# Late gate groups, squares added on GpSimd, and a last norm shared by three engines in a hybrid layer

### Which function is being tuned?

```python
def rms_norm(x, g):                       # over the 1024 features
    return x * rsqrt(mean(x * x) + EPS) * g

# x: (4, 4096, 1024); 8 heads x 64 attention channels and 512 channels of gated convolution
q, k, v, gate_b, gate_c, x_in = split(rms_norm(x, g_mix) @ w_in)
attn = dilated_window_attention(q, k, v, rel_bias)   # 3 patterns: (128,1) (512,4) (2048,16)
conv = gate_b * causal_dwconv3(gate_c * x_in, w_short_conv)
x = x + concat(rms_norm(attn, g_attn_out), rms_norm(conv, g_conv_out)) @ w_out
x = x + cross_attention(rms_norm(x, g_xattn), rms_norm(mem, g_mem))   # 4 heads, 256 memory tokens
up = causal_dwconv3(rms_norm(x, g_ffn) @ w_up, w_ffn_conv) + b_ffn_conv   # 2 x 2816 columns
x = x + (silu(up_gate) * up_val) @ w_down
return rms_norm(x, g_final)
```

### Which lines change?

Three of the 60 gate groups are taken out of the rounds and put behind them; the other fillers are spread over all 52 rounds, with three rounds taking two where eleven did. The order of the output projection of the first block changes with them: all eight convolution halves are placed before or beside the first attention halves, and the attention half waits chunk by chunk. Weights of the last channel chunk get buffers and a semaphore of their own. The order of the weight loads on GpSimd's queue and of the residual loads (xres) on SyncE's changes; the first residual load is split, its first 12 columns behind all gate groups. In cross-attention's norm (blocks 2 to 4) GpSimd adds the upper four chunks of squares to the lower four, so TensorE sums four; in the feed-forward's norm (blocks 0 to 3) it does so twice, so TensorE sums two. In the last block of the final norm ScalarE multiplies three of the eight chunks by the gain, GpSimd multiplies these by the reciprocal root, VectorE does the other five, and the stores are eight.

```diff
 NCB, CBW = 5, 412
+N_TAIL = 12
 FBW, NFB = 410, 5
 NPAIR, NSLOT = 22, 3
...
 C_GMIX, C_GX, C_GMEM, C_GFFN, C_GFIN, C_GATT, C_GCONV, C_WSC, C_WFC, C_BFC, C_FLAG, C_EPS, C_TINY = \
...
-    FILL_END = N_RD - 5
-    twice = [R for R in range(FILL_END) if group_of[R] is not None and group_of[R][1] != "x" and not group_of[R][2]]
-    twice = twice[0:N_BCX - 2 - FILL_END]
-    fill_of, left_ = {}, bcx_items[2:]
-    for R in range(FILL_END):
+    N_LATE = 3
+    n_fill = N_BCX - 2 - N_LATE
+    twice = [R for R in range(N_RD) if group_of[R] is None][0:n_fill - N_RD]
+    fill_of, left_ = {}, bcx_items[2:N_BCX - N_LATE]
+    for R in range(N_RD):
         take_ = 1 + (R in twice)
         fill_of[R], left_ = left_[0:take_], left_[take_:]
     assert not left_
     prod_at, taps_at = {}, {}
-    for oc, j in conv_units:
...
-    bank_turn = [F_BANK[1], F_BANK[0]] + S_BANK[1:4] + [O_BANK[1], O_BANK[0]] + S_BANK[0:1]
-    bank_no["ost", 0, 0] = F_BANK[0]
+    bank_turn = S_BANK[1:4] + [F_BANK[0], O_BANK[1], O_BANK[0], F_BANK[1]] + S_BANK[0:1]
+    bank_no["ost", 0, 0] = F_BANK[bcx_no[fill_of[R_ST][-1]] % 2]
     for key in (("ost", 0, 1), ("ost", 1, 0)):
         bank_no[key] = S_BANK[0]
...
                     place(("dn", j, hd - 1))
-            if 2 <= j + 1 < NEB:
-                place(("xst", j + 1))
+                if hd == 2 and 2 <= j + 1 < NEB:
+                    place(("xst", j + 1))
         if j == 0:
             place(("dn", 0, 3))
         else:
@@ -476,7 +485,7 @@
                 place(("xo", j - 1, oc))
                 if oc == 0 and j < NEB:
                     place(("dn", j, 3))
-                if oc == 3 and j >= 2:
+                if oc == 6 and j >= 2:
                     place(("fst", j - 2))
     for q, j in up_items:
...
-        pe.wait_ge(s_mx, 2)
+        bcx(*bcx_items[-3])
+        bcx(*bcx_items[-2])
+        pe.wait_ge(s_mx, 1)
+        pe.wait_ge(d_wout, 16)
+        conv_half(0)
+        ostat(0, 1)
+        bcx(*bcx_items[-1])
+        for oc in range(1, 6):
+            conv_half(oc)
         for oc in range(8):
-            b = bank_no["op", 0, oc]
+            half_of(0, 1, oc, bank_no["op", 0, oc]).then_inc(s_og, 1)
+            free[bank_no["op", 0, oc]] = (s_oadd, oc + 1)
+            if oc == 0:
+                ostat(1, 0)
+                conv_half(6)
+            if oc == 1:
+                conv_half(7)
             if oc == 6:
                 ostat(1, 1)
-            if oc == 7:
-                half_of(0, 0, oc, take(b))
-            half_of(0, 1, oc, b).then_inc(s_og, 1)
-            free[b] = (s_oadd, oc + 1)
...
-            pe.wait_ge(s_xsq, j + 1)
             b = bank_no["xst", j]
-            sums(b, sq2, 8, EB[j][1], s_xst)
+            if j < 2:
+                pe.wait_ge(s_xsq, j + 1)
+                sums(b, sq2, 8, EB[j][1], s_xst)
+            else:
+                pe.wait_ge(s_xq, j - 1)
+                sums(b, sq2, 4, EB[j][1], s_xst)
             free[b] = (s_xln, j + 1)
...
-            sums(b, sqf3, 8, n, s_fst)
+            if j == NFB - 1:
+                pe.wait_ge(s_fsq, j + 1)
+                sums(b, sqf3, 8, n, s_fst)
+            else:
+                pe.wait_ge(s_fq, 2 * j + 2)
+                sums(b, sqf3, 2, n, s_fst)
             free[b] = (s_fln, j + 1)
...
-                act.wait_ge(s_cv1, N_CV)
+                act.wait_ge(s_cv1, cv_no[3, min(j + 1, NCB - 1)])
+                if j == 1:
+                    act.wait_ge(s_u1, N_CV)
             if j >= 1 and m != 3:
                 act.wait_ge(s_ost, m - 1)
-            a.activation(out=sqo3[half][:, :, 0:n], in_=mix3[half][:, :, e0:e0 + n], func=AF.Square).then_inc(s_osq, 1)
+            a.activation(out=(sqo_c0 if m == 0 else sqo3[half])[:, :, 0:n], in_=mix3[half][:, :, e0:e0 + n], func=AF.Square).then_inc(s_osq, 1)
         def ors(j, half):
...
                 table(R // 13 + 1)
-            if R == N_RD - 4:
+            if R == R_SQ:
                 osq(0, 0)
+            if R == R_ST:
...
         recip_of(N_RD - 1)
+        c_copy(3, NCB - 1)
         act.wait_ge(s_at, N_GR)
         a.activation(out=sqo_a0[:, 3, 0:n0], in_=attnT3[:, 3, 0:n0], func=AF.Square).then_inc(s_osq, 1)
...
+        for oc in Z_POOL:
+            f0, n = fblk[NFB - 1]
+            o = xall3[:, oc, 2 + f0:2 + f0 + n]
+            a.activation(out=o, in_=o, func=AF.Copy, scale=vcol(C_GFIN + oc)).then_inc(s_zg, 1)
...
-            scaled(part, part, 4, (C_GCONV, C_GATT)[half], rso[half][j % 2][:, 0:n]).then_inc(s_mx, 1)
+            for c in range(4):
+                i = v.scalar_tensor_tensor(out=part[:, c, :], in0=part[:, c, :], scalar=vcol((C_GCONV, C_GATT)[half] + c),
+                                           in1=rso[half][j % 2][:, 0:n], op0=ALU.mult, op1=ALU.mult)
+                if c == 3:
+                    i.then_inc(s_mx, 1)
+                elif (j, half) == (0, 1):
+                    i.then_inc(s_mc, 1)
         def finish(R):
...
         def oadd(j, ocs=range(8)):
             e0, n = EB[j]
-            dve.wait_ge(d_xres[j], 16)
             for oc in ocs:
+                dve.wait_ge(d_xres[j], 32 if j == 0 else 16)
                 dve.wait_ge(s_og, 8 * j + oc + 1)
...
+        onorm(0, 0)
         finish(N_RD - 1)
+        for u in taps_at.get(N_RD - 1, []):
+            conv_taps(*u)
+        for R in sorted(prod_at):
+            if R >= N_RD:
+                for u in prod_at[R]:
+                    conv_prod(*u)
+        conv_u(3, NCB - 1)
         onorm(0, 1)
+        conv_taps(3, NCB - 1)
+        conv_prod(3, NCB - 1)
         oadd(0, range(0, 2))
         onorm(1, 0)
...
             if j < NEB:
-                for hd in range(3):
+                for hd in range(2):
                     pnorm(j, hd)
                 if 2 <= j + 1 < NEB:
                     hq_of(j + 1)
+                pnorm(j, 2)
                 pnorm(j, 3)
...
-            for oc in range(8):
+            for oc in range(8) if j < NFB - 1 else Z_DVE:
                 o = xall3[:, oc, 2 + f0:2 + f0 + n]
...
         for i in range(NVST):
             pool.wait_ge(d_vst[i], 16 * (N_TILE // NVST))
         g.dma_start(out=tab[3], in_=tbh[:, 1536 * 3:1536 * 4]).then_inc(d_tab3, 16)
-        for oc in (2, 3):
-            pool.wait_ge(s_bg, bcx_no["B", oc - 2, NCB - 1])
-            load_wb(oc)
+        pool.wait_ge(s_bg, bcx_no["B", 0, NCB - 1])
+        load_wb(2)
+        pool.wait_ge(s_bg, bcx_no["B", 1, NCB - 1])
+        pool.wait_ge(s_qk, hp_bt[1])
+        for i in (1, 2, 0):
+            g.dma_start(out=wb_last[i], in_=w_bcx_d[384:512, 1024 * i:1024 * i + 1024].rearrange("p (a b) -> p a b", a=8)).then_inc(d_wbl, 16)
+        pool.wait_ge(s_av, hp_av[2])
+        g.dma_start(out=w_xqT3, in_=w_xqT_d).then_inc(d_wxq, 16)
         pool.wait_ge(s_bg, bcx_no["B", 2, NCB - 1])
         pool.wait_ge(s_p, hp_bt[2])
         g.dma_start(out=w_out3, in_=w_out_d).then_inc(d_wout, 16)
-        pool.wait_ge(s_av, hp_av[2])
-        g.dma_start(out=w_xqT3, in_=w_xqT_d).then_inc(d_wxq, 16)
         pool.wait_ge(s_av, N_AV)
+        pool.wait_ge(s_oadd, 8)
         g.dma_start(out=w_xo3, in_=w_xo_d).then_inc(d_wxo, 16)
...
+        def squares_added(sq3, h, n, done):
+            g.tensor_tensor(out=sq3[:, 0:h, 0:n], in0=sq3[:, 0:h, 0:n], in1=sq3[:, h:2 * h, 0:n], op=ALU.add).then_inc(done, 1)
         pool.wait_ge(s_og, 8 * NEB)
         pool.wait_ge(s_mx, 2 * NEB)
-        for q in range(NSLOT):
-            load_pair(q)
+        for j in range(NEB + 1):
+            if 2 <= j + 1 < NEB:
+                pool.wait_ge(s_xsq, j + 2)
+                squares_added(sq2, 4, EB[j + 1][1], s_xq)
+            if j == 1:
+                for q in range(NSLOT):
+                    load_pair(q)
+            if j >= 2:
+                pool.wait_ge(s_fsq, j - 1)
+                squares_added(sqf3, 4, fblk[j - 2][1] + 2, s_fq)
+                pool.wait_ge(s_fq, 2 * (j - 2) + 1)
+                squares_added(sqf3, 2, fblk[j - 2][1] + 2, s_fq)
         for i, (q, j) in enumerate(up_items):
             n = fblk[j][1]
...
+        pool.wait_ge(s_zg, len(Z_POOL))
+        for oc in Z_POOL:
+            o = xall3[:, oc, 2 + f0:2 + f0 + n]
+            g.tensor_tensor(out=o, in0=o, in1=rsz[NFB - 1][:, 0:n], op=ALU.mult).then_inc(s_zp, 1)
     @block.sync
...
-        for j, (e0, n) in enumerate(EB):
-            if j == 2:
-                sp.wait_ge(s_ost, 2)
-            sy.dma_start(out=xall3[:, :, e0:e0 + n], in_=xT[:, :, E0 + e0:E0 + e0 + n]).then_inc(d_xres[j], 16)
-        for j, (f0, n) in enumerate(fblk):
+        sp.wait_ge(s_bg, bcx_no["B", 3, NCB - 2])
+        def load_res(j, e0, e1):
+            sy.dma_start(out=xall3[:, :, e0:e1], in_=xT[:, :, E0 + e0:E0 + e1]).then_inc(d_xres[j], 16)
+        load_res(0, N_TAIL, EB[0][1])
+        load_res(1, EB[1][0], EB[2][0])
+        sp.wait_ge(s_bg, N_BCX)
+        load_res(0, 0, N_TAIL)
+        sp.wait_ge(s_ost, 2)
+        load_res(2, EB[2][0], EB[3][0])
```

(81 more changed lines are left out.)

2 lines of the change are left out of this document (removed).

### Where does the old version spend its time?

How to read it: one execution, slowest core, us unless ns; L and a number is a source line. 1 busy time by engine, 2 the same in 40 slices (tenths; PEclk the granted TensorE clock), 3 DMA queues, 4 the chain that set the end, 5 groups by cost and what they waited for, 6 DMA issues and landing times.

```text
span 1078.6 us, 20715 instructions; the slowest of 8 cores (1075.2 to 1078.6 us)
## 1 busy us (share of the span) xinstructions
PE 1014.9 (94%) x7455; PEld 584.0 (54%) x7455; DVE 658.9 (61%) x1172; ACT 562.0 (52%) x844; POOL 145.9 (14%) x167
## 2 busy tenths in 40 slices
PE   2899999899999679999999999999999999999995
PEld 0455567465665546555555555555555555555553
DVE  2575421577777557665565798888888887123334
ACT  3445644667676556345545566666666665012111
POOL 0000010000000000000000144434444435000000
PEclk9999999999999989999999999999999999999998
DMA  9686675813324587030000022222221114802334
GB/s 209 184 222 190 159 122 111 199 31 90 57 64 63 96 199 192 1 60 1 1 1 1 0 40 40 39 41 39 40 39 33 32 37 75 141 2 63 63 63 125
DMA packets 53603, 85.38 MB, mean 79 GB/s; under 512 B 28032, under 2 KB 41472, under 8 KB 51456
## 3 DMA queue, kind: packets, MB, share of 16 engines
q0 software_dynamic: 10320, 35.68, 20.1%
q1 hardware_dynamic: 43184, 48.39, 16.7%
HBM read 107.14 MB, written 12.58 MB: 111 GB/s over the span
## 4 chain that ended last, share of the span: by engine, by line
PE 87%; DVE 4%; ACT 4%; issue 2%; DMA 2%; DVEq 0%; ACTq 0%; SPq 0%
PE psall L525 57%; PE psall L905 14%; PE psall L731 5%; PE psall L651 5%; PE psall L551 5%; PE psall L625 2%; DMA xs<-xb 2%; ACT p L1016 1%; DVE hN L1239 1%; ACT rec L998 1%; DVE p L1330 0%; DVE hf L1222 0%; DVE attnT L1313 0%; DVE xres L1463 0%; DVE t L1263 0%
## 5 line engine op out<-in xcount | busy, mean ns | idle before, releaser
L525 PE MATMUL psall<-hf,wup 128*128 128x412 bf16 (+1 forms) x1760 | 308.3, 336 | 0.3 <-DVE tg L1453 0.3
L525 PEld LDWEIGHTS psall<-hf,wup 128*128 128x128 bf16 x1760 | 170.4, 97 | 137.9 <-issue 0.7
L1563 POOL TENSOR_TENSOR act<-tg,tv 128x410 bf16<-128x410 f32 (+1 forms) x110 | 116.2, 1056 | 313.4 <-ACT tg L1175 313.4
L905 PE MATMUL psall<-act,wdn 128*128 128x410 bf16 (+1 forms) x880 | 155.4, 336 | 0.0
L905 PEld LDWEIGHTS psall<-act,wdn 128*128 128x128 bf16 x880 | 85.8, 97 | 67.8
L1187 ACT ACTIVATE tv<-psall,vecs 128x410 f32<-128x410 f32 (+1 forms) x110 | 76.1, 692 | 64.2 <-PE psall L525 64.2
L1449 DVE SCALAR_TENSOR_TENSOR tv<-psall,vecs,tv 128x410 f32<-128x410 f32 (+1 forms) x110 | 70.7, 643 | 47.2 <-ACT tv L1187 47.2
L1187 ACT ACTIVATE tg<-psall,vecs 128x410 f32<-128x410 f32 (+1 forms) x110 | 76.0, 691 | 38.2 <-PE psall L525 38.2
L525 PE MATMUL psall<-hown,wb 128*128 128x410 bf16 (+1 forms) x480 | 93.5, 341 | 0.9 <-ACT qT L962 0.7
L1481 DVE TENSOR_TENSOR xres<-psall,xres 128x410 f32<-128x410 f32 (+1 forms) x40 | 23.3, 584 | 105.0 <-PE psall L905 105.0
L1199 ACT ACTIVATE sqz<-xres 128x410 bf16<-128x410 f32 (+1 forms) x40 | 21.3, 543 | 126.7 <-DVE xres L1481 126.7
(11 more groups left out here) (139 smaller groups left out, 1341.4 us busy)
## 6 DMA issues: line engine op xcount, KB each, us to landing
wup<-w_up POOLq DMA_DIRECT2D x22, 512.0 KB, 5.2
xs<-xb SPq DMA_DIRECT2D x7, 1536.0 KB, 11.3
yT<-xres SPq DMA_DIRECT2D x16, 410.0 KB, 5.6
wdn<-w_down POOLq DMA_DIRECT2D x8, 704.0 KB, 13.8
xres<-xT SPq DMA_DIRECT2D x3, 1640.0 KB, 22.1
xs<-xb SPq DMA_DIRECT2D x4, 1024.0 KB, 6.3
vscr<-vst SPq DMA_DIRECT2D x32, 128.0 KB, 7.5
V<-vscr SPq DMA_DIRECT2D x8, 512.0 KB, 8.1
```

The source lines that it names most:

```text
L525: m = t.matmul(out, lhsT=lhsT, rhs=rhs, start=i == 0, stop=i == len(pairs) - 1)
L905: x = t.matmul(bank(b, n), lhsT=wdn3[oc][:, q, :], rhs=act_of(j, q)[:, 0:n], start=q == 0, stop=q == NPAIR - 1)
L1563: g.tensor_tensor(out=act_of(j, q)[:, 0:n], in0=tg[i % 3][:, 0:n], in1=tv[i % 3][:, 0:n], op=ALU.mult).then_inc(s_ab, 1)
```

### How long did it take before?

| | before |
|---|---|
| time, median of 3 | 1079.92 us |
| the profiled execution's own time | 1080.12 us |
| its span on the slowest core (all cores: 1075.2 to 1078.6) | 1078.6 us |
| TensorE matmul busy | 1014.9 us (94%) |
| VectorE busy | 658.9 us (61%) |
| ScalarE busy | 562.0 us (52%) |
| GpSimd busy | 145.9 us (14%) |
| of it the 1760 matmuls of the up projection | 308.3 us |
| share of TensorE in the chain that ended last | 87% |
| TensorE busy, 376 to 390 us, at a mean granted clock of 0.76 | 7.66 us |
| TensorE busy, 480 to 625 us, at 1.00 | 143.99 us |
| TensorE busy, 625 to 911 us, at 1.00 | 285.66 us |
| the five residual loads (xres) are issued from | 378.86 us |

### Did it help?

Change in run time: +0.46%.

| | before | after |
|---|---|---|
| time, median (6 runs each) | 1080.89 us | 1085.99 us (1084.18 to 1088.61) |
| ratio to before | 1 | 1.0046, 95% interval 1.0032 to 1.0061 |
| the profiled execution's own time | 1080.12 us | 1087.66 us |
| its span on the slowest core | 1078.6 us | 1086.1 us |

What follows compares the result with a forecast made beforehand. TensorE, 94% busy, was taken to bound the kernel, so a removed matmul saves its own time. Gains of 6.3 (squares), 6 (moved gate groups) and 0.7 us (end) sum to 13 us, so 1067 us; predicted 1067.5, range 1062 to 1073.5.

Steps and rivals of the forecast that it cites:

- the moved gate groups: End of the attention: eight gate groups fill 6.8 us idle and 1.3 us of slow clock, less about 2: 6 us gained.
- The squares: Norms of cross-attention and feed-forward: 12 and 24 matmuls dropped, 36 x 0.175 us, 6.3 us gained.
- GpSimd's additions: Cross-attention and feed-forward norms: additions on an idle GpSimd take about 4 and 6 us a block, sums moved later by about that.
- The end: Last block's final norm and stores: gains little, with the smaller last store 0.7 us.
- The term that was wrong: Tail: VectorE does five of eight products that take 4.53 us together, saving 1.7 us.
- ScalarE's gain products: Tail: three of 0.55 us stand between last square and logarithm, whose idle time covers only 0.57 us.
- The smaller last store: End of the kernel: counted within the small gain of 0.7 us there.
- The strongest rival: Split residual load over 10 us late, cross-attention blocks each wait 2 us for GpSimd's sums: 1083 us; chance of slower 0.05.

### Why was the prediction wrong?

It forecast 1067.5 us (1062 to 1073.5) with a chance of 0.90 for faster. The kernel became 5.0 us slower, from 1080.9 to 1086.0 us. The main cause of the measured outcome is the mixer part, the new places of the gate groups with the order of the output projection and of the loads that goes with them: with that part alone put back as it was the kernel took 1080.98 us, 5.6 us less than with it. Two faults in it are shown, each mended by itself. Their sizes do not add up: the two edits and the end put back gave 3.6, 3.8 and 3.7 us, 11.1 together, against a loss of 5.0, and in the stretches of the median core about 2, 2 and 2.6 us of them are seen. The rest is not assigned: which core is slowest differs from run to run, and the kernel after was timed in six executions and not again beside the edits.

**The step that failed** is the one that priced the moved gate groups: "Eight gate groups, eight matmuls of 0.175 us each, move into this stretch, which I price at 6 us gained". It counted the idle time at the new place, the end of the attention, as gain and took for granted that TensorE, 97% busy in the earlier rounds (132.6 of 137 us from 213 us on, core 0), would get there earlier by the full time of what was taken away. It did not. In those rounds TensorE also waits for VectorE's division of the attention output (12.4 us on core 0 between 190 and 380 us, 5.7 before), and the extra fillers had stood in those gaps. With the change the stretch between the 2nd and the 15th of the 20 logarithms that ScalarE takes of softmax denominators (one for each group of rounds) has ten gate groups fewer, 14 us of matmuls, and is 4.2 us shorter (119.0 to 114.8). The other way round, with the matmuls of eight gate groups done twice in rounds that the change had relieved (11.2 us), they cost 4.2 us there: six of them 0.2 to 0.3 us each, two the full 1.4 us. A high busy share did not mean that TensorE bounded these rounds.

**The first fault: where the doubled rounds went.** Three rounds still take two gate groups, and the change puts them among the first four, which make only scores. The first score to the second logarithm grew from 26.2 to 28.5 us. With only these three moved among the later rounds, the kernel took 1081.92 us, 3.6 us less; 2 us of it are seen in the rounds of each core. The prediction does not mention this line of the diff.

**The second fault: the order behind the last round.** The last rounds did become shorter with the fillers in them, by 5.1 us (51.5 to 46.4); the 4.54 us wait and the slow clock that the prediction wanted to fill lay there. Behind them 5.9 us were given back (8.8 to 14.7 us). The second of the late gate groups takes the bank that VectorE's gate product of the previous unit must free; VectorE does the last division first, so TensorE waited 4.0 us with convolution halves and the sum of the attention squares behind it in its list, and then ran at half clock (0.50 granted, eight matmuls in 2.89 instead of 1.56 us). With three convolution halves and that sum put ahead of it, and nothing else changed, the kernel took 1082.92 us, 3.8 us less, and the wait was 0.89 us. The prediction had treated gate groups as work that is always ready. That there are gate groups behind the last round is not the fault: with all of them inside the rounds the time was 1081.37 us against 1081.92 us, no difference that the intervals allow to claim.

The attention halves took another 3.2 us (72.2 to 75.4), and that is not of this fault, as they take 75.4 us with no late group too. Eight matmuls (one convolution half, one sum of squares), 1.4 us, now stand behind the first attention half instead of ahead of it, and TensorE waits 1.7 us for ScalarE's squares where it waited 0.3; what delays those squares was not looked into.

**What makes the slowest core.** The median core lost 2.6 us (1077.8 in the runs beside the experiments to 1080.4), the slowest 4.9 us (1079.4 to 1084.3). In the profiled execution core 7 took 11.5 us from the 16th to the 17th logarithm, the others 7.2 us. The windows of core 7 (busy us of PE, PEld, DVE, ACT, POOL with instruction counts, granted clock, DMA share, GB/s) and, below, the same windows of core 4:

```profile
core 7: us, PE busy (x) PEld busy (x) DVE busy (x) ACT busy (x) POOL busy (x), PEclk, DMA share, GB/s
350.00:353.00 3.00, 1.31 (x31) 0.99 (x26) 0.51 (x3) 2.29 (x4) 0.00 (x0) 0.70 1.07 164
353.00:356.00 3.00, 3.00 (x18) 1.14 (x17) 0.38 (x1) 0.00 (x0) 0.00 (x0) 0.50 1.06 158
```

```profile
350.00:353.00 3.00, 3.00 (x66) 1.96 (x64) 1.19 (x4) 2.15 (x4) 0.00 (x0) 1.00 1.03 161
353.00:356.00 3.00, 3.00 (x42) 2.02 (x40) 2.47 (x5) 1.63 (x2) 0.00 (x0) 1.00 1.06 169
```

On core 7 TensorE was idle for over half of the window from 350 us; the granted clock was 0.70 there and then 0.50 (the 1.2 GHz level), while core 4, busy all through, kept 1.00. What TensorE waited for is no engine and no data: its timeline names no releaser ("issue"), and core 7 has in this window a packet of instructions that core 4 has not (queue, packets, MB, share of the 16 DMA engines):

```profile
352.55 2.89 PE L534 MATMUL psall<-hown,wbl 128*128 128x410 bf16 x8 [1.69 <-issue]
q8 instruction: 1, 0.02, 1.9%
```

It is 16 KB on queue 8 and landed at 350.96 us; core 4 had its own at 348.07 us, ahead of the same matmuls, and did not wait. In the eight kernels' traces, from the first score to the last attention half, TensorE has 84 waits of over 0.4 us of this kind, and every one ends 1.1 to 1.6 us after such a packet has landed. So TensorE waited for its own next instructions, whose load goes through the same DMA engines as the weights (busy share 1.07 in that window) and lands at another moment on every core; that the full engines delay it is likely and was not tried. Before the change four cores had such a wait, of 0.5 to 1.9 us, at this place too, and the clock there stayed at 1.00 on all eight. On core 7 it cost 4.3 us: 1.7 of waiting, and most of the rest by matmuls at half clock behind it. With the matmuls of eight gate groups done twice all eight cores wait there, 1.9 to 2.7 us, and all take 10.9 to 11.7 us.

The Trainium skill, "TensorE: Matmul & The Clock Gate", section "What's actually happening", says that a gate passes only a part of the clock's pulses while the engine is idle and that activity releases it; by that rule, the trace agrees: both levels are there, and the lower one follows idle time.

**The squares: right in kind, 6.3 us forecast, 3.9 kept.** The 36 matmuls are gone. Cross-attention is 4.7 us shorter and the up projection 0.8 us longer. GpSimd's additions, forecast at 4 and 6 us, took 3.3 and 3.3 + 2.2 us, and TensorE waited only 0.6 us for them:

```profile
L1609 POOL TENSOR_TENSOR sqf<-sqf 128x1648 bf16<-128x1648 bf16 x4 | 13.2, 3307 | 54.5 <-ACT sqf L1146 54.5
L1609 POOL TENSOR_TENSOR sqf<-sqf 128x824 bf16<-128x824 bf16 x4 | 8.9, 2222 | 0.6
```

Of the forecast's 36 x 0.175 = 6.3 us, 2.4 us are missing; it put GpSimd's work beside VectorE's at nothing. On core 4 new waits of TensorE add up to 2.0 us: 0.6 us for GpSimd's sums, 0.3 us for a residual addition of VectorE, and 1.7 instead of 0.6 us for ScalarE's squares of the last block; one of 0.3 us fell away. A likely source of the last two, not tried by itself, is VectorE, which the additions slow down. Its feed-forward norm products on core 4, before and after (mean ns behind the busy time), and below each the residual addition, which reads one operand from PSUM:

```profile
L1222 DVE SCALAR_TENSOR_TENSOR hf<-xres,vecs,rsf 128x412 bf16<-128x412 f32 x24 | 13.6, 640 | 0.0
L1395 DVE TENSOR_TENSOR xres<-psall,xres 128x410 f32<-128x410 f32 x24 | 13.0, 579 | 7.5 <-PE psall L525 7.5
```

```profile
L1256 DVE SCALAR_TENSOR_TENSOR hf<-xres,vecs,rsf 128x412 bf16<-128x412 f32 x24 | 21.2, 955 | 0.0
...
L1434 DVE TENSOR_TENSOR xres<-psall,xres 128x410 f32<-128x410 f32 x24 | 12.3, 572 | 1.3 <-PE psall L534 1.3
```

The mean of the products with both inputs in SBUF went from 640 to 955 ns, that of the additions from 579 to 572. The mean hides how it happens (ns, min/median/max):

```profile
L1256 DVE SCALAR_TENSOR_TENSOR hf<-xres,vecs,rsf x24: 635/642/3684, 539.0 to 595.4; 128x412 bf16<-128x412 f32 x24
```

Twenty-one of the 24 still take 0.64 us. The other three take 3.66, 3.68 and 2.13 us, and each of these ends 0.4 us behind the end of the GpSimd addition that it met: VectorE's product does not run slower, it stands until the addition is over. That is the rule of the Trainium skill, "SBUF — State Buffer", section "Who interferes with whom": VectorE's second SBUF input comes through a read interface that it shares with GpSimd, and an operation with at most one such input (and outside certain faster modes) is not disturbed. The trace agrees on both kinds.

**The end: 0.7 us gained was forecast, 2.2 us lost.** The term that was wrong is VectorE's: five products at 0.57 us were to take 2.8 us, and they took 5.17 us, 0.6 more than the eight before, as three of them stood beside GpSimd's three (1.28 to 1.52 us each; the two behind took 0.63). All read two tensors from SBUF. ScalarE's gain products cost 0.9 us, about what the prediction saw (three of 0.55 us, less 0.57). The smaller last store, taken for a small gain, cost 0.6 us: 4.4 instead of 3.75 us passed from the last product to the end. With the end alone put back as it was the kernel took 1081.90 us, and from the last matmul to the end 11.5 us instead of 14.1.

**The residual loads did not matter.** The prediction took off 2 us for the small last piece of the first residual load, and made it the strongest way to the other side. The piece landed 4.6 us after its issue (size in KB, us to landing, core 4), and VectorE's first residual addition did not wait for it:

```profile
xres<-xT SPq DMA_DIRECT2D x1, 48.0 KB, 4.6
```

The strongest rival was thus the wrong one; what is shown of the loss came from two orders in the engines' lists and from the end. Whether the two mended orders together would bring the kernel below the time before was not tried.

### What carries over to other kernels?

A filler's price is read where it stands: compare the length of a round with it and one without it, not TensorE's busy share; here 1.4 us of matmuls cost about 0.25 us in most later rounds and the full 1.4 us in a few. Before work is put behind the last step of a stage as "always ready", follow what frees its buffer, and place what needs no other engine ahead of it. When VectorE and GpSimd share a chain of products and VectorE's read two tensors from SBUF, count each as standing until GpSimd's is over, and look at the longest of a group, not only at its mean. Where one core alone is slow, look for waits that end by "issue" and for instruction packets before them.

### What did the hardware show that was not expected?

VectorE's product of two f32 SBUF operands, 128x408, took 1.28 to 1.52 us beside GpSimd's multiplications (1.04 to 1.38 us each) against 0.57 us from one to the next alone, so eight on one engine (4.52 us) beat five and three on two (5.17 us); beside an addition of 3.3 us a product with a bf16 result took 3.7 us. And the same program lost 4.3 us on one core and nothing on seven in one stretch, because a 16 KB load of TensorE's instructions landed 2.9 us or more later on that core than on the others and the clock fell in the 1.69 us wait that followed.
